# Six block ends of a streaming-encoder kernel: a semaphore barrier in place of one that drains GpSimd's descriptor queue

## The chip, the cores and the metric

The kernel runs on one core of one Trainium2 chip. The metric is the device time of one execution in microseconds (us); the time given is the median of several runs. The profile comes from one further execution, recorded by the hardware profiler. The engines are called as in the profile: PE is the matrix engine (PEld its weight loads), DVE the vector engine, ACT the scalar engine, POOL is GpSimd, SP the engine that mostly issues DMAs. A name with a q behind it (POOLq) is that engine's sequencer, which reads the engine's program, waits on semaphores and hands work to the engine.

## The reference, cut to what matters

One inference step of a one-layer encoder over 1024 prompt frames, 8 streams of 16 frames each and 16 meta tokens, model width 1024, all in float32:

```
p  = rms_norm(h, w_norm) @ w_in                      # all branch inputs and both gates
o_rec, state = hgrn2_scan(...)                       # recurrence, 4 heads of 128
o_att = attend(q, k, v, bias, valid, sinks)          # windowed attention, 8 heads of 64
h  = h + (sigmoid(ga) * (y_rec @ Wb_a) + sigmoid(gb) * (o_att @ Wb_b)) @ w_out
x  = rms_norm(h, w_norm_ffn)                         # router: best of 4 groups, best 2 of its 8 experts
h  = h + sum over the 2 chosen experts of weight * (silu(x @ wg[e]) * (x @ wu[e])) @ wd[e]
```

It returns the new h for prompt and streams, and the new caches and states.

## The kernel before, in words

The program is six blocks, one after the other: `project` (the input projection), `recur` (the recurrence, with part of the gates), `attend` (attention, with the rest of the gates), `merge` (the branch and output products, the residual, the router and the placing of tokens into expert slots), `experts` (24 units, each three quarters of one expert's slots and a quarter of a shared one's, with their three weight matrices of 2 MB each streamed in), and `overflow` (experts with more tokens than slots; with this data it finds none, so each engine only reads the count and skips).

In each block every engine has a program of its own, written in one function per engine. Within a block the engines wait for each other by semaphores alone. At the end of a block each engine runs a DRAIN, tells POOL by a semaphore that it has arrived, and waits until POOL releases all. These instructions have the line of the function that opens the block, and are called a barrier here: L133 ends `project`, L450 `recur`, L1054 `attend`, L1675 `merge`, L2069 `experts`, L2331 `overflow`. The fourth barrier is L1675, the fifth L2069.

What POOL issues as DMAs, in order of the program:

- `recur`: one load of a table (L615), whose semaphore POOL waits on at the block's end. A second kind of line on POOL is `pool.drain()`, a DRAIN written in the block's own program (L649 here).
- `attend`: the load of `wg` (L1211), two memsets, an explicit `pool.drain()` (L1215), then the loads of `wb` (L1220) and `wb1` (L1234, the last thing POOL does).
- `merge`: 18 indirect scatters of a token number and weight into the slot table `tab` (L1818, two for each of nine token tiles). After the sixteenth, POOL clears `xs` (L1822) and has an explicit `pool.drain()` (L1823). At the end come two indirect gathers of token rows, for the first two units (L1827): `xs[0]`, counted by semaphore `s_xs[0]`, then `xs[1]`, by `s_xs[1]`.
- `experts`: 22 more gathers (L2138), and for each of 24 units two indirect scatters that add the unit's rows to `y_prompt` (L2146) and `y_sample` (L2149), 48 in all. The last two are the last thing that POOL does; `s_add` counts them.
- `overflow`: none with this data.

PE begins `experts` with the transposes of unit 0 (L2281), which wait for `s_xs[0]` alone. SP's weight loads of that block wait for PE's products (`s_g`, `s_u`, `s_d`), so they follow PE. POOL's program in `overflow` is

```
            pool.memset(tick[:, :], 0.0)      # L2402
            pool.drain()                      # L2403
            each(pool, body)                  # L2358: read the count, skip
            pool.wait_ge(T.s_add, 32 * UNITS)
```

In `overflow` ACT loads its function table (L2409), copies one column, drains (L2412) and reads the count; DVE first clears `vxs` (L2435).

Of the kernel before, what the change touches and what calls it, by code (L numbers as in the profile page):

```python
# [130 lines left out]
def project(nc, A, T, ps):  # L131

    with ExitStack() as ctx:  # L133
# [54 lines left out]

        T.used = [s_eye, s_vec, s_keep, s_rstd, s_xs, s_xt, s_xn, s_job, s_exp, s_f, s_kin, s_ln, s_save, s_tb, s_rv, s_vd] + x_in + w_in + s_free

        block = ctx.enter_context(nc.Block())

        @block.sync
        def _(sp):
# [253 lines left out]
def recur(nc, A, T, ps):  # L448

    with ExitStack() as ctx:  # L450
# [87 lines left out]
        T.used_r = [s_const, s_mk, s_eb, s_dl, s_dle, s_qe, s_kc, s_kd, s_kt, s_kdn, s_dd, s_e, s_qk, s_lv, s_m, s_ma, s_o, s_su,  # L538
                    s_s, s_sq, s_ss, s_r, s_y, s_yt, s_mx, s_out, s_zw, s_st, s_qm, s_vm, s_so, s_sn, s_sw, s_wgt, s_hg, s_he,
                    s_sg, s_gj, s_ge, s_gs, s_gw] + s_xt  # L540
        block = ctx.enter_context(nc.Block())

        def later(i, n):

# [507 lines left out]
def attend(nc, A, T, ps):  # L1052

    with ExitStack() as ctx:  # L1054
# [82 lines left out]
        s_sv = m.sem("a_sv")  # L1137
        s_sk = m.sem("a_sk")
        s_ss = m.sem("a_ss")
        block = ctx.enter_context(nc.Block())  # L1140

        @block.sync
        def _(sp):
# [526 lines left out]
def merge(nc, A, T, ps):  # L1670
# [4 lines left out]
    with ExitStack() as ctx:  # L1675
# [72 lines left out]
        s_ox = m.sem("m_ox")  # L1748
        s_sc = m.sem("m_sc")
        s_ix = m.sem("m_ix")  # L1750
        block = ctx.enter_context(nc.Block())
        STEPS = NT + 3
        here = lambda t: 0 <= t < NT
        rank_expert = T.tab.rearrange("(r e) c -> r e c", e=NE)
# [310 lines left out]
def experts(nc, A, T, ps):  # L2065
# [3 lines left out]
    with ExitStack() as ctx:  # L2069
# [31 lines left out]
        s_y = m.sem("e_y")  # L2101
        s_add = T.s_add
        s_cnt = m.sem("e_cnt")
        block = ctx.enter_context(nc.Block())
        here = lambda u: 0 <= u < UNITS
        own = lambda u: unit_experts(u)[0]
        shared = lambda g: unit_experts(3 * g)[1]
# [221 lines left out]
def overflow(nc, A, T, ps):  # L2329

    with ExitStack() as ctx:  # L2331
# [20 lines left out]
        s_dve = m.sem("v_dve")  # L2352
        s_act = m.sem("v_act")
        s_add = m.sem("v_add")
        block = ctx.enter_context(nc.Block())

        def each(eng, body):
            n = eng.value_load(T.n_over[0:1, 0:1], min_val=0, max_val=OVER)  # L2358
# [143 lines left out]
def program(nc, A):  # L2502
    with ExitStack() as ctx:
# [48 lines left out]
        with ExitStack() as mix:  # L2552
            m = Memory(nc, mix)
            T.akv = m.sb("akv", [P, MT + 1, 4 * HD])
            T.aq = m.sb("aq", [P, NT, AH * HD])
            with ExitStack() as rec:
                m = Memory(nc, rec)
                T.wmixT = m.sb("wmixT", [P, KC])
                T.lb = m.sb("lb", [P, H])
                T.oml = m.sb("oml", [P, H])  # L2560
                T.v = m.sb("v", [P, MT + 1, HW])
                T.qT = m.sb("qT", [P, NT, HW])
                T.kT = m.sb("kT", [P, MT + 1, HW])
                T.bT = m.sb("bT", [P, MT + 1, HW])
                T.whg = nc.alloc_sbuf_tensor_at("whg", [P, KC, HW], F32, offset=212960)
                project(nc, A, T, ps)
                recur(nc, A, T, ps)
            m = Memory(nc, mix)
            T.hole = m.sb("hole", [P, KC, 512])
            T.wb = m.sb("wb", [P, KC, 512])  # L2570
            T.s_wb = m.sem("wb_in")
            attend(nc, A, T, ps)
            merge(nc, A, T, ps)
        experts(nc, A, T, ps)
        overflow(nc, A, T, ps)


# [64 lines left out]
```

How the kernel before makes its waits and increments, by code:

```python
        @block.sync  # L193
# [1 line left out]
            def load_x(t):  # L195
                src = A.x_prompt[0, t * P:(t + 1) * P, :] if t < PT else (
                    A.x_sample.rearrange("b s d -> (b s) d") if t == ST else A.meta_tokens)
                if t >= XS:
                    sp.wait_ge(s_xt, t - XS + 1)
                sp.dma_start(xbuf[0:rows(t), t % XS, :], src).then_inc(x_in[t % XS], 16)
# [1 line left out]
            def load_w(b):  # L202
                _, c0, n = blocks[b]
                if b >= 2:
                    sp.wait_ge(s_job, ends[b - 2])
                for u in (2 * b, 2 * b + 1):
                    k0 = KC // 2 * (u % 2)
                    sp.dma_start(wslot[u % 4][:, :, 0:n],
                                 A.w_in[0].rearrange("(k p) n -> p k n", p=P)[:, k0:k0 + KC // 2, c0:c0 + n]
                                 ).then_inc(w_in[u % 4], 16)
# [12 lines left out]
            for b in range(1, len(blocks)):  # L223
                load_w(b)
                if b == 3:
                    sp.dma_start(T.whg[:, :, :], A.w_in[0].rearrange("(k p) n -> p k n", p=P)[:, :, C_HG:C_HG + HW]).then_inc(T.s_whg, 16)
                if b == 2:
                    sp.wait_ge(s_rv, 2)
                    sp.dma_start(T.relv_dram.rearrange("o (h n) -> (o h) n", h=AH), relv[:, :]).then_inc(s_vd, 16)
                    sp.wait_ge(s_vd, 16)
# [8 lines left out]
                                     T.xnT[:, :, t * P:(t + 1) * P]).then_inc(s_save, 16)  # L239
            sp.wait_ge(s_save, 16 * NT)
            sp.wait_ge(s_vd, 32)
```

## Time and profile before

| what | value |
|---|---|
| device time, median of 3 runs | 1792.91 us (1790.47 to 1793.58) |
| span of the profiled execution, first to last instruction | 1795.1 us |
| device time of the profiled execution itself | not recorded apart from its span |
| PE busy | 1651.7 us, 92% |
| DVE, ACT, POOL busy | 501.5, 485.9, 201.8 us |
| mean granted PE clock | 0.969 |
| HBM read and written | 279.05 and 54.20 MB |

The span is one execution's, so it is compared with its own parts; it lies 2.2 us, or 0.12%, above the median of the runs. Lines such as L1675 are those of the kernel's source. In the answers about one line, durations are in nanoseconds as least, median and largest, followed by the start of the first and last in us.

### The profile page before, as it was taken

Reading aid. Unit: us, or ns where it says so; the run is one execution under the profiler, and the core shown is the slowest. Engines: PE = TensorE matmul, PEld = TensorE weight load, DVE = VectorE, ACT = ScalarE, POOL = GpSimd, SP = SyncE. Lnnn points to the kernel's source line nnn. Section 1 sums busy time; section 2 is a strip of 40 time slices with the busy share of each in tenths; the row PEclk is TensorE's granted clock in tenths of the full one; section 3 lists DMA queues with packets and bytes.
Section 4 is the critical chain, followed back from the end, with each engine's and each line's share of the span. In section 5 each row is a group of like instructions: output and inputs, shape, how many; then the busy total and the mean of one; then the engine's idle time right before and its main releaser. Section 6 shows DMA issues by size and latency. Waiting matters only on the chain. (4 is left out here: it accounts for less than half of the span.)

```text
span 1795.1 us, 26431 instructions
## 1 busy us (share of the span) xinstructions
PE 1651.7 (92%) x10427; PEld 777.6 (43%) x10427; DVE 501.5 (28%) x1168; ACT 485.9 (27%) x1146; POOL 201.8 (11%) x185
## 2 busy tenths in 40 slices
PE   7999999888889799999969999958999999999996
PEld 3545664455455355555524554432333333333331
DVE  2111300766764233333213324331211111111110
ACT  2255211465643344444201010001111111111111
POOL 0000000222222000000000000020111112111112
PEclk9999999899999899999889999978999999999998
DMA  4513100210037311010282221365999999999983
GB/s 142 165 61 106 47 0 25 91 37 29 24 103 237 97 42 47 29 58 18 102 321 82 94 82 66 150 231 192 375 366 385 405 377 393 406 400 387 408 324 74
DMA packets 84724, 313.21 MB, mean 174 GB/s; under 512 B 20280, under 2 KB 44000, under 8 KB 71024
## 3 DMA queue, kind: packets, MB, share of 16 engines
q1 hardware_dynamic: 62928, 231.44, 34.0%
q10 hardware_dynamic: 9136, 54.85, 7.5%
q0 software_dynamic: 12560, 25.52, 5.4%
q8 instruction: 71, 1.16, 0.3%
q14 instruction: 29, 0.24, 0.0%
HBM read 279.05 MB, written 54.20 MB: 186 GB/s over the span
## 5 line engine op out<-in xcount | busy, mean ns | idle before, releaser
L2273 PE MATMUL ps<-ed,hT 128*32 128x512 f32 x1152 | 171.0, 597 | 7.5 <-DMA fd<-w_expert_down 5.9
L2273 PE MATMUL ps<-eg,xsT 128*32 128x512 f32 x1152 | 172.7, 602 | 4.5 <-DVE hid L2220 3.2
L2273 PE MATMUL ps<-eu,xsT 128*32 128x512 f32 x1152 | 169.6, 593 | 7.0 <-DMA fu<-w_expert_up 7.0
L1540 PE MATMUL ps<-wg,xt 128*128 128x512 f32 x384 | 174.0, 600 | 0.0
L2273 PE MATMUL ps<-fg,xsT 128*32 128x512 f32 x384 | 172.3, 602 | 0.0
L2273 PE MATMUL ps<-fd,hT 128*32 128x512 f32 x384 | 170.7, 598 | 0.0
L2273 PE MATMUL ps<-fu,xsT 128*32 128x512 f32 x384 | 169.3, 594 | 0.0
L2208 DVE TENSOR_TENSOR xsT<-ps,wnT 128x512 f32<-128x512 f32 x48 | 30.9, 686 | 459.3 <-PE ps L2281 459.3
L284 PE MATMUL ps<-wbuf,wide 128*128 128x512 f32 (+1 forms) x360 | 145.1, 558 | 3.2 <-DMA wbuf<-w_in 2.7
L2015 PE MATMUL ps<-wo,mgT 128*128 128x512 f32 x288 | 127.2, 595 | 2.8 <-DVE o_lg L1923 2.8
L2171 ACT ACTIVATE ys<-ps,slots 128x512 f32<-128x512 f32 x48 | 30.4, 684 | 326.9 <-PE ps L2273 284.5
L2001 PE MATMUL ps<-wb,wide 128*128 128x512 f32 x256 | 113.5, 596 | 1.8 <-PEq L1054 1.8
L1540 PEld LDWEIGHTS ps<-wg,xt 128*128 128x128 f32 x384 | 70.1, 191 | 83.6 <-issue 83.6
L2273 PEld LDWEIGHTS ps<-eg,xsT 128*32 128x32 f32 x1152 | 50.6, 112 | 119.0 <-issue 117.2
L284 PEld LDWEIGHTS ps<-wbuf,wide 128*128 128x128 f32 x360 | 68.5, 193 | 71.3 <-issue 68.7
L272 PE MATMUL ps<-wide,wbuf 128*128 128x512 f32 (+1 forms) x288 | 96.5, 491 | 0.0
L2273 PEld LDWEIGHTS ps<-ed,hT 128*32 128x32 f32 x1152 | 47.6, 110 | 112.0 <-issue 110.2
L2273 PEld LDWEIGHTS ps<-eu,xsT 128*32 128x32 f32 x1152 | 47.1, 110 | 110.4 <-issue 110.4
L2015 PEld LDWEIGHTS ps<-wo,mgT 128*128 128x128 f32 x288 | 53.5, 190 | 65.0 <-issue 61.2
L2001 PEld LDWEIGHTS ps<-wb,wide 128*128 128x128 f32 x256 | 48.4, 192 | 59.5 <-issue 59.5
L936 PE MATMUL ps<-whg,wide 128*128 128x512 f32 x144 | 72.9, 629 | 0.0
L2146 POOL DMA_INDIRECT y_prompt<-ys,idx x24 | 38.0, 1584 | 297.2 <-DMA y_sample<-ys,l_idx 210.4
(343 smaller groups left out, 2206.6 us busy)
## 6 DMA issues: line engine op xcount, KB each, us to landing
eg<-w_expert_gate SPq DMA_DIRECT2D x23, 2048.0 KB, 18.5
eu<-w_expert_up SPq DMA_DIRECT2D x23, 2048.0 KB, 17.5
ed<-w_expert_down SPq DMA_DIRECT2D x23, 2048.0 KB, 17.6
fg<-w_expert_gate ACTq DMA_DIRECT2D x7, 2048.0 KB, 18.4
fu<-w_expert_up ACTq DMA_DIRECT2D x7, 2048.0 KB, 15.9
fd<-w_expert_down ACTq DMA_DIRECT2D x7, 2048.0 KB, 15.8
gt<-g_dram SPq DMA_DIRECT2D x9, 1024.0 KB, 5.7
wbuf<-w_in SPq DMA_DIRECT2D x7, 1024.0 KB, 7.4
```

The source lines that it names most:

```text
L272: last = pe.matmul(bank[:, 0:tn], w(k)[:, a * P:(a + 1) * P], T.xnT[:, k, t0:t0 + tn], start=(k == 0), stop=(k == KC - 1))
L284: last = pe.matmul(bank[0:rows(a), 0:n], T.xnT[:, k, c0:c1], w(k)[:, 0:n], start=(k == 0), stop=(k == KC - 1))
L936: mm = pe.matmul(psh[:, :], XK(b, k), whg[:, k, :], start=(k == 0), stop=(k == KC - 1))
L1540: mm = pe.matmul(ps[2 + (n + j) % 2][:, :], x, wg[j][:, k, :], start=(k == 0), stop=(k == KC - 1))
L2001: last = pe.matmul(ps[2 * c + g][:, :], T.mixT[:, t, kk * P:(kk + 1) * P], wb[c][:, kk, :], start=(k == 0), stop=(k == H - 1))
L2015: last = pe.matmul(ps[6 + c][:, :], mgT[:, k * P:(k + 1) * P], wo[:, k, c * 512:c * 512 + 512], start=(k == 0), stop=(k == KC - 1))
L2146: pool.indirect_dma_start(out=A.y_prompt[0], out_offset=bass.IndirectOffsetOnAxis(ap=T.idx[:, u:u + 1].bitcast(U32), axis=0), in_=ys[:, u ...
L2171: act.activation(ys[:, u % 2, c * 512:c * 512 + 512], ps[2 + c][:, :], ACT.Copy, scale=T.slots[:, u, 1:2])
L2208: last = dve.tensor_tensor(xsT[:, u % 2, c * 512:c * 512 + 512].rearrange("p (k n) -> p k n", n=P), ps[4 + c][:, :].rearrange("p (k n) -> ...
L2273: last = pe.matmul(bank[c, :], rows[:, c], mine if q < 3 else other, start=start, stop=stop)
```

## The change

Each of the six blocks is opened with an argument that changes its end. The engines other than POOL still run a plain DRAIN; the meeting of the five is made by semaphore instructions alone, and POOL has no DRAIN in it. The explicit `pool.drain()` lines in the blocks' own programs stay. Nothing else differs.

```diff
-        block = ctx.enter_context(nc.Block())
+        block = ctx.enter_context(nc.Block(no_gpsimd_drain=True))
```

The same line is changed in `project`, `recur`, `attend`, `merge`, `experts` and `overflow`.

## Rows read from the trace of the kernel before

**Rows 1.** The page: the profiled execution.
```profile
span 1795.1 us, 26431 instructions
```

**Rows 2.** Busy time by stretch, `experts`: length, busy by engine, granted clock, DMA share, GB/s.
```profile
1214.90:1792.30 577.40, 546.69 (x4898) 184.04 (x4898) 78.31 (x120) 87.74 (x146) 98.69 (x71) 0.98 0.90 349
```

**Rows 3.** The lines of the first and third barrier: durations in ns, start in us.
```profile
L133 POOLq EVENT_SEMAPHORE  x2: 17/17/17, 308.4 to 308.5; - x2
...
L133 ACTq DRAIN  x1: 614/614/614, 307.8 to 307.8; - x1
...
L1054 POOLq DRAIN  x1: 8792/8792/8792, 853.4 to 853.4; - x1
...
L1054 ACTq DRAIN  x1: 1512/1512/1512, 892.7 to 892.7; - x1
```

**Rows 4.** The line of the fourth barrier, between `merge` and `experts`.
```profile
L1675 POOLq EVENT_SEMAPHORE  x2: 17/17/17, 1214.4 to 1214.8; - x2
...
L1675 DVEq DRAIN  x1: 19/19/19, 1207.0 to 1207.0; - x1
L1675 POOLq DRAIN  x1: 6275/6275/6275, 1208.0 to 1208.0; - x1
```

**Rows 5.** The two gathers of L1827: the first's landing, then both's.
```profile
DMA to landing us min/median/max: 4.3/4.3/4.3
...
L1827 POOL DMA_INDIRECT xs<-x_dram,idx x2: 1008/1030/1053, 1207.7 to 1209.1; - x2
...
DMA to landing us min/median/max: 4.3/4.7/5.0
```

**Rows 6.** Instructions in order of time: start, duration, engine, line, operation.
```profile
565.78 1.00 POOL L1211 DMA_DIRECT2D wg<-w_in  x1 [14.58 <-POOLq L450]
...
1190.57 1.60 POOL L1818 DMA_INDIRECT tab<-o_pair,o_dest  x1 [0.30 <-issue]
1190.69 1.35 DVE L1916 TENSOR_SCALAR xo<-hr,o_rs 128x1024 f32<-128x1024 f32 x1
...
1214.92 1.94 PE L2281 MATMUL ps<-eye,xs 128*128 128x128 f32 x8 [16.27 <-PEq L1675]
...
1792.58 0.91 DVE L2435 MEMSET vxs<- 128x1024 f32 x1 [26.04 <-PEq L2069]
```

**Rows 7.** Granted clock in the first microseconds of `experts`, columns as in rows 2.
```profile
1220.00:1222.00 2.00, 2.00 (x16) 0.54 (x12) 0.00 (x0) 0.00 (x0) 0.00 (x0) 0.52 0.31 125
```

**Rows 8.** Explicit drains on POOL, each with the landing of the DMA before it.
```profile
L1215 POOLq DRAIN  x1: 9174/9174/9174, 565.8 to 565.8; - x1
...
DMA to landing us min/median/max: 9.1/9.1/9.1
...
L1823 POOLq DRAIN  x1: 9321/9321/9321, 1189.1 to 1189.1; - x1
...
DMA to landing us min/median/max: 7.1/7.1/7.1
```

**Rows 9.** The fifth barrier's drain on POOL and the last scatter with its landing.
```profile
L2069 POOLq DRAIN  x1: 9002/9002/9002, 1783.1 to 1783.1; - x1
...
L2149 POOL DMA_INDIRECT y_sample<-ys,l_idx x1: 1553/1553/1553, 1784.6 to 1784.6; - x1
...
DMA to landing us min/median/max: 4.5/4.5/4.5
```

**Rows 10.** `overflow`: POOL's explicit drain and the arrivals at the last barrier.
```profile
L2403 POOLq DRAIN  x1: 171/171/171, 1792.3 to 1792.3; - x1
...
L2331 POOLq DRAIN  x1: 53/53/53, 1793.6 to 1793.6; - x1
...
L2331 ACTq DRAIN  x1: 14/14/14, 1794.8 to 1794.8; - x1
```

**Rows 11.** What PE waited for from 1214 us to the end: total, times, longest.
```profile
PE ps L2273 <- DMA fu<-w_expert_up: 7.0, 5, 2.7
PE ps L2273 <- DMA fd<-w_expert_down: 5.9, 4, 2.6
```

More of the change, by code:

```diff
@@ L540, in recur @@
                     s_sg, s_gj, s_ge, s_gs, s_gw] + s_xt
-        block = ctx.enter_context(nc.Block())
+        block = ctx.enter_context(nc.Block(no_gpsimd_drain=True))
         def later(i, n):
@@ L1139, in attend @@
         s_ss = m.sem("a_ss")
-        block = ctx.enter_context(nc.Block())
+        block = ctx.enter_context(nc.Block(no_gpsimd_drain=True))
         @block.sync
@@ L1750, in merge @@
         s_ix = m.sem("m_ix")
-        block = ctx.enter_context(nc.Block())
+        block = ctx.enter_context(nc.Block(no_gpsimd_drain=True))
         STEPS = NT + 3
@@ L2103, in experts @@
         s_cnt = m.sem("e_cnt")
-        block = ctx.enter_context(nc.Block())
+        block = ctx.enter_context(nc.Block(no_gpsimd_drain=True))
         here = lambda u: 0 <= u < UNITS
@@ L2354, in overflow @@
         s_add = m.sem("v_add")
-        block = ctx.enter_context(nc.Block())
+        block = ctx.enter_context(nc.Block(no_gpsimd_drain=True))
         def each(eng, body):
```

## The prediction

> **What bounds the kernel now.** I read the page first: PE is busy for most of the span of 1795.1 us [rows 1], so a barrier can be worth something only where PE, or the end of the program, stands behind it. The view of busy time by stretch then says what stage follows the dearest barrier: `experts`, 577.4 us long with PE busy 546.69 of them and the DMA engines at 0.90 [rows 2]. Whoever starts that stage earlier moves all of it, if neither the clock nor the weight stream takes it back. After that I asked for the line of each barrier. It shows each engine's DRAIN, and POOL's two semaphore instructions, the first of which follows the last arrival and the second of which releases all. The question at each is who arrives last.
>
> **The change part by part.**
>
> *Barriers one to three.* They are of one pattern. At the first, ACT's drain ends at 307.8 + 0.61 = 308.4 and POOL's two semaphore instructions stand at 308.4 and 308.5 [rows 3]; POOL itself had been idle. At the third, POOL's drain is long, 8.79 us from 853.4, as it sits behind a 2 MB load, but it is over at 862.2, while ACT arrives at 892.7 + 1.51 = 894.2 [rows 3]. The second is alike, with SP last. So the drains that go here lie wholly beside other engines' work (32 us more of it at the third): worth 0, and at most their own tail, should that work ever end first. What the change adds is unknown, as no row shows a barrier of semaphore instructions alone. From below: nothing, as the number of hops may stay the same, and the hop that rows show is 0.1 us [rows 3]. From above: at the fourth barrier POOL's two semaphore instructions stand 0.4 us apart [rows 4]; if the new form cost that at each of six, it is 2.4 us. A gain of more than that one hop of 0.1 us each is excluded, since the release still has to follow the last arrival. The instructions are 17 ns each [rows 3], which is near the low end, so I take a loss of 0.03 us each, 0.2 us in all.
>
> *Fourth barrier.* Here POOL is last. DVE has arrived at 1207.0, but POOL's drain runs from 1208.0 for 6.275 us to 1214.3, the release is at 1214.8 [rows 4], and PE's first matmul at 1214.92 [rows 6]. The drain holds for the two gathers: they are issued at 1207.7 and 1209.1, the first lands after 4.3 us and the second after 5.0 us [rows 5], at 1212.0 and 1214.1, and the drain ends 0.2 us later. PE needs the first alone. POOL's sequencer got to its drain at 1208.0, while the first gather was still being issued (1.05 us from 1207.7), so a semaphore instruction in the drain's place can be sent at about 1208.0; by then all others have arrived. ACT's table load and the small load that SP issues then fall into PE's wait. The next thing late is `s_xs[0]`, at 1212.0, plus a hop of 0.1: PE starts at 1212.1 rather than 1214.9, a gain of 2.8 us. Bounds: if it had to wait for the second gather too, it would start at 1214.1 + 0.1 and gain 0.7 us; if the hop costs nothing, 2.9 us. I take 2.8, as the semaphore that PE waits on counts the first gather alone. `xs[1]`, at 1214.1, is due only after unit 0's first products. POOL's own next gather, SP's loads and ACT's loads all wait for PE, so they come 2.8 us earlier too, and behind POOL's queue nothing is held.
>
> What a drain on POOL counts shows in the rows: it ended 0.2 us after the second gather's landing [rows 4, 5], and the explicit one at L1215 ended at 565.8 + 9.17 = 574.97, just behind a load issued at 565.78 that landed 9.1 us later [rows 6, 8]. The Trainium skill (PSUM — Partial Sum Buffer, Engine vs sequencer instructions) says that an increment by a sequencer instruction can fire while earlier work is still in flight, and that a drain waits until the engine is idle. The trace agrees with the second half (574.97) and no run here shows the first; by that rule the new barrier opens at 1208.0, and if it did not hold, POOL's arrival would wait for the second gather's issue to end at 1209.1 + 1.0 = 1210.1. Both are ahead of 1212.0, so the sum is the same.
>
> *Fifth barrier and the end.* The last scatter is issued at 1784.6 and lands 4.5 us later, at 1789.1, but POOL's drain lasts from 1783.1 for 9.0 us, to 1792.1 [rows 9]. It outlives the landing by 3.0 us. Why matters, because `overflow` has an explicit drain on POOL at L2403, 0.17 us long now [rows 10], which stays. Compare what each drain had behind it since the last one: L1215 one DMA, 0.1 us past the landing; L1675 four (two scatters, two gathers), 0.2 us; L1823 sixteen, 1189.1 + 9.32 = 1198.4 against 1190.57 + 7.1 = 1197.7 [rows 6, 8], 0.7 us; L2069 seventy (22 gathers, 48 scatters), 3.0 us. That is about 0.043 us for each DMA issued since the last drain, an estimate from these rows. So I expect the cost to move, not go: with the fifth barrier open early, L2403 becomes the drain that waits for the last scatters, and it has 74 DMAs behind it, since the fourth barrier no longer clears four: 3.0 + 4 x 0.043 = 3.2 us past the landing. (L1823 likewise has 18, 0.1 us more; it lies beside DVE's routing of the last token tile, for which POOL's next scatter waits, and without that cover it costs the 0.1.)
>
> What does get hidden is what came after the release in `overflow`: ACT's table load, its copy and the reading of the count, which made ACT the last arrival at 1794.8 [rows 10]. They now run under the scatters. POOL's own chain stays behind L2403: from that drain's end, 1792.3 + 0.17, to its arrival, 1793.6 + 0.05 [rows 10], 1.2 us, and 0.2 us from the last arrival to the end, as now (1794.8 to 1795.1). Before: from landing to end 1795.1 - 1789.1 = 6.0 us. After: 3.2 + 1.2 + 0.2 = 4.6 us. Gain 1.4 us. Bounds: with L2403 not waiting for anything, POOL only waits for `s_add` at the landing: 0.3 us to the end, gain 5.7. From below, if DVE's memset (0.91 us), now released in the midst of the scatters' issue, held them for all its length, gain 0.5. I take 1.4, as both explicit drains that followed DMAs did wait for them.
>
> *Sum.* 2.8 + 1.4 - 0.2 = 4.0 us: span 1795.1 - 4.0 = 1791.1. That span is 2.2 us above the median of the runs, so for the median 1792.9 - 4.0 = **1788.9 us**, 0.22% faster. The ends of all terms: 2.9 + 5.7 - 0 = 8.6 us at best (1784.3), 0.7 + 0.5 - 2.4 = a loss of 1.2 us at worst (1794.1). 0.2%, 3.6 us, is about what a measurement of this kernel can tell from no change; the forecast stands just beyond it.
>
> **The rivals.**
>
> *A. The start's gain is taken back* (chance 0.12). PE restarts at half clock, and the granted clock is 0.52 still from 1220 to 1222 [rows 7]. If the clock rose at the same moment as before rather than after the same work, 2.8 us of early work would be done at half speed and half the gain stay: 1.4 + 1.4 - 0.2 = 2.6, 1790.3 us. Against it: the stretch before the rise holds the transposes and some twenty matmuls, work that moves with PE.
>
> *B. The scatters' issue is held* (0.10). In `merge` one scatter took 1.60 us to issue, where a gather took 1.0 to 1.05 [rows 5], while DVE ran a 1.35 us operation [rows 6]. If the memset of `vxs` does this to the scatter issued beside it: 0.6 us later, 1789.5 us; at most 0.9. The Trainium skill (SBUF — State Buffer, SBUF: two separate sides) says that DVE in a 2-port mode locks GpSimd out of the shared port, so that it can't write descriptors. The slow scatter agrees; that the memset is of that kind no run here shows.
>
> *C. L2403 does not wait* (0.06). Then the tail's whole 5.7 is gained: 2.8 + 5.7 - 0.2 = 8.3, 1784.6 us. For it: the drain is 0.17 us now, but with nothing left behind it. Against it: L1215 and L1823.
>
> *D. Nothing happens* (0.05). POOL's arrival is still held until its DMAs have landed, by an instruction that takes the drain's place. Then 1792.9.
>
> *E. Slower* (0.07). The weight stream is at 0.90 of the DMA engines, and PE waits 12.9 us in nine waits of up to 2.7 us for `fu` and `fd` [rows 2, 11]. These come from SP's and ACT's queues, paced by different products; moved start times of POOL's gathers against them could make more waits. From 4.0 us more (three more such waits of half length) the gain is gone; if they doubled, 1788.9 + 12.9 = 1801.8 us. For it: the share of 0.90. Against it: every load of the stage hangs on PE, so all should move as one.
>
> **How the numbers follow.** The forecast's own case has the rest, 0.60, between 1787.5 and 1790. The range takes in the main case, A and B, 0.82 in all, that is 1787.5 to 1790.3, with 1.3 and 1.5 us more at the ends, some half of what the three runs spread (1790.47 to 1793.58): 1786.2 to 1791.8. Faster by over 0.2% (below 1789.3): two thirds of the main case, since its centre is only 0.4 us beyond the bound, C, and some of B: 0.50. Slower by over 0.2%: most of E, 0.05. Within: 0.45.
>
> **What would show it.** In the changed profile POOL should have no DRAIN at the six barrier lines; L1675's releases at 1208 and PE's first L2281 at 1212.1, right after the first gather's landing; the length from there to the last scatter unchanged within 1 us; L2403's drain some 9 us long, ending about 3 us past the last landing; POOL, not ACT, last at the end. I am wrong if PE starts L2281 only past 1214, if the stretch from L2281 to the last scatter grows, or if L2403 is short.

## The result, and the profile after

| comparison | before, median us | changed, median us | ratio, 95% interval |
|---|---|---|---|
| the measurement that the prediction is held to, 7 runs each | 1790.47 (1787.63 to 1793.86) | 1784.15 (1781.36 to 1786.79) | 0.996 [0.9951, 0.997] |

The changed kernel is faster by 6.3 us where 4.0 were forecast, and its time of 1784.15 us lies 2.05 us below the stated range, and just below the best case of its sum (1784.3). The ratios in this document are those on record; they differ by up to 0.0005 from what the two medians give. The profiled execution of after has a span of 1784.9 us and took 1786.79 us in all, so the time of an execution is its span and about 1.9 us. By that rule the profiled execution of before, with its span of 1795.1 [rows 1], took some 1797 us: near the longest of its kernel (1798.0 over 95 runs), which matters below.

**The fourth barrier.** The line of L1675 after, as in [rows 4], and the instructions in order of time around it, as in [rows 6]:

```profile
L1675 POOLq EVENT_SEMAPHORE  x2: 17/17/17, 1210.0 to 1210.0; - x2
...
L1675 DVEq DRAIN  x1: 19/19/19, 1208.9 to 1208.9; - x1
```

```profile
1209.63 1.05 POOL L1827 DMA_INDIRECT xs<-x_dram,idx  x1 [5.55 <-DVEq L1992]
1210.16 1.28 ACT L2164 ACT_TABLE_LOAD   x1 [10.96 <-PEq L1675]
...
1210.98 1.01 POOL L1827 DMA_INDIRECT xs<-x_dram,idx  x1 [0.30 <-issue]
...
1214.03 1.97 PE L2281 MATMUL ps<-eye,xs 128*128 128x128 f32 x8 [13.30 <-DMA xs<-x_dram,idx]
```

POOL has no DRAIN on the line any more. Its two semaphore instructions stand at 1210.0, after DVE's drain and in the midst of the first gather's issue, and ACT starts its table load at 1210.16, when the second gather is not even issued. What released PE is now named as the DMA of `xs`, not the barrier. From the first gather's issue to PE's first matmul it is 1214.03 - 1209.63 = 4.40 us, where it was 1214.92 - 1207.71 = 7.21: 2.81 us less.

**Barriers one and three.** Their lines after, as in [rows 3]:

```profile
L133 POOLq EVENT_SEMAPHORE  x2: 17/17/17, 307.5 to 307.6; - x2
...
L133 ACTq DRAIN  x1: 614/614/614, 306.8 to 306.8; - x1
```

```profile
L1054 POOLq EVENT_SEMAPHORE  x2: 17/17/17, 893.7 to 893.8; - x2
...
L1054 ACTq DRAIN  x1: 1512/1512/1512, 892.1 to 892.1; - x1
```

ACT's drain still ends just ahead of the release (306.8 + 0.61 = 307.4, release 307.6; 892.1 + 1.51 = 893.6, release 893.8), so nothing was won, and the hop is as it was within 0.1 us.

**The tail.** POOL's explicit drain, which lasted 171 ns [rows 10], then the arrivals at the last barrier, then the tail in order of time:

```profile
L2403 POOLq DRAIN  x1: 9307/9307/9307, 1774.2 to 1774.2; - x1
```

```profile
L2331 POOLq EVENT_SEMAPHORE  x2: 17/17/17, 1784.7 to 1784.8; - x2
...
L2331 ACTq DRAIN  x1: 14/14/14, 1777.6 to 1777.6; - x1
```

```profile
1772.93 1.55 POOL L2146 DMA_INDIRECT y_prompt<-ys,idx  x1 [5.87 <-ACTq L2172]
1774.19 1.28 ACT L2409 ACT_TABLE_LOAD   x1 [2.15 <-PEq L2069]
...
1774.48 0.91 DVE L2435 MEMSET vxs<- 128x1024 f32 x1 [17.85 <-PEq L2069]
1774.79 1.55 POOL L2149 DMA_INDIRECT y_sample<-ys,l_idx  x1 [0.31 <-issue]
...
1775.76 0.70 POOL L2402 MEMSET vtick<- 128x1 f32 x1
```

The fifth barrier's wait of 9.0 us [rows 9] has turned up at L2403, 9.3 us long, as forecast. It ends at 1783.5, and POOL is last at the end. The others had arrived by 1777.6. What was not forecast is the landing of the last scatter. The DMAs of the 6.4 us from the last scatter's issue, first after, then before (packets of the queue, MB, share of the engines; last the issue and its landing):

```profile
q0 software_dynamic: 288, 0.35, 38.4%
q8 instruction: 1, 0.02, 0.9%
q14 instruction: 1, 0.01, 0.3%
issues: line engine op xcount, KB each, median us to landing
y_sample<-ys,l_idx POOLq DMA_INDIRECT x1, 5.6
```

```profile
q0 software_dynamic: 288, 0.35, 38.1%
issues: line engine op xcount, KB each, median us to landing
y_sample<-ys,l_idx POOLq DMA_INDIRECT x1, 4.5
```

The same 288 packets of the scatters land 1.1 us later, and two instruction fetches (queues of the kind `instruction`) now lie among them. The scatter to `y_prompt`, issued 1.9 us ahead, is not later: it lands 5.5 to 5.9 us after its issue in all 17 traces of the study. From the last scatter's issue to the end it is 1784.9 - 1774.79 = 10.1 us, where it was 10.5: 0.4 us less, not 1.4.

**The stages.** What PE waited for in `experts`, as in [rows 11]:

```profile
PE ps L2273 <- DMA fu<-w_expert_up: 3.6, 4, 1.0
...
PE ps L2273 <- DMA fd<-w_expert_down: 2.4, 4, 1.3
```

That is 6.0 us instead of 12.9. The table has the length of each stage in eight of the 17 traces of this study, worked out from the starts of the instructions at its ends (us). "To gather" is `merge` up to the first gather's issue, "opening" from there to PE's first L2281, "experts" from there to the last scatter's issue, "tail" from there to the end.

| kernel | project | recur | attend | to gather | opening | experts | tail | span |
|---|---|---|---|---|---|---|---|---|
| before, first profile | 308.6 | 256.6 | 329.2 | 313.3 | 7.21 | 569.7 | 10.49 | 1795.1 |
| before again | 308.1 | 258.7 | 329.4 | 313.0 | 7.37 | 561.6 | 10.49 | 1788.6 |
| fourth only | 307.3 | 258.0 | 327.8 | 315.9 | 4.44 | 560.9 | 10.63 | 1784.9 |
| blocks 1, 2, 3, 6 | 308.9 | 256.4 | 329.6 | 312.9 | 7.21 | 561.3 | 10.68 | 1787.0 |
| all but fourth | 308.9 | 256.6 | 329.3 | 312.9 | 7.09 | 562.9 | 9.78 | 1787.5 |
| all six (after) | 307.7 | 258.1 | 328.0 | 315.8 | 4.40 | 560.8 | 10.11 | 1784.9 |
| all six, second | 308.2 | 256.3 | 328.8 | 313.1 | 4.29 | 560.5 | 10.20 | 1781.4 |
| all six, third | 307.8 | 256.2 | 329.0 | 313.1 | 4.26 | 560.7 | 10.25 | 1781.3 |

The opening and the tail follow the change, and so, by less, does `recur`. There PE waits 0.46 us for DVE ahead of one group of L989 in all five traces in which blocks 1 to 3 end as before, and in none of the twelve in which they have the new end (before, then blocks 1, 2, 3, 6):

```profile
536.26 0.46 PE L989 MATMUL ps<-qk 128*32 128x32 f32 x32 [0.46 <-DVEq L834]
```

```profile
536.34 0.46 PE L989 MATMUL ps<-qk 128*32 128x32 f32 x32
```

The middle of the stage, from the first DRAIN of L634 to the last, is 207.7 or 207.8 us long in the five and 207.3 or 207.4 in the twelve. In three of the five (fourth only, experiments 5 and 6), and in none of the twelve, the granted clock is also at its lower level for about 3 us just behind that place, and the rest of the stage lasts 23.9 us instead of 22.3 (fourth only, then blocks 1, 2, 3, 6, columns as in [rows 2]; the clock is the third number from the end):

```profile
537.00:540.00 3.00, 3.00 (x5) 1.14 (x4) 0.00 (x0) 2.78 (x8) 0.00 (x0) 0.50 1.06 401
```

```profile
539.10:542.10 3.00, 3.00 (x9) 1.33 (x8) 0.00 (x0) 2.87 (x8) 0.00 (x0) 1.00 1.05 399
```

No barrier stands at that place, and what removes the wait there isn't shown. The new ends bring more instructions (26449 in the trace instead of 26431), so the code behind them lies elsewhere; that this is the reason is a guess. The beginning of `recur` has two lengths as well (26.3 to 27.4 or 28.6 to 28.8 us), in kernels of both kinds.

`merge` up to the gather has one of two lengths (about 313.0 or 315.8) whatever the kernel. It is long in four of the 17 traces, and in these alone the clock is at its lower level near 1170 us (after, then all six, third):

```profile
1169.00:1172.00 3.00, 2.42 (x9) 2.10 (x10) 0.44 (x1) 0.44 (x1) 1.39 (x2) 0.50 1.01 431
```

```profile
1166.00:1169.00 3.00, 1.69 (x12) 1.36 (x11) 0.59 (x2) 1.22 (x4) 1.93 (x2) 1.00 1.02 437
```

`experts` was 8 us longer in the one profile that the prediction had to work from than in the second profile of the same kernel. A reader who subtracts the span of after from [rows 1] finds 10.2 us, and 9 of them are in `experts`, where no barrier changed anything.

### The profile page after: what moved, and what is told of

It is laid out like the page before. It is cut to its first block and busy times, and to the rows that moved or that the text cites. A ratio compares the mean times of both kernels' runs of the same rounds, so it can differ in the third digit from the quotient of the medians.

```text
span 1784.9 us, 26449 instructions
## 1 busy us (share of the span) xinstructions
PE 1648.0 (92%) x10427; PEld 775.3 (43%) x10427; DVE 501.6 (28%) x1168; ACT 486.0 (27%) x1146; POOL 201.9 (11%) x185
```

## The experiments

Unless told otherwise an experiment's edit is the argument of the block's opening, and each is compared with runs of the kernel before on the same chip, among which its own runs lie.

**1. The fourth barrier alone.** `merge` alone has the new end.

```diff
 # in merge
-        block = ctx.enter_context(nc.Block())
+        block = ctx.enter_context(nc.Block(no_gpsimd_drain=True))
```

> Only the block `merge` ends with the semaphore barrier. My sum: PE's first transposes of `experts` start right behind the first gather's landing, 2.8 us sooner after the gather's issue than in the kernel before, and nothing else changes: 2.8 us faster, ratio 0.9984. Rival W (opening this barrier early also shortens the stage `experts` itself, by fewer waits of PE on weight transfers): 5 us or more faster, ratio 0.997 or less. Rival N (the fourth barrier is worth nothing, the gain is elsewhere): ratio 1.000.

Measured: 1787.48 us (12 runs) against 1791.0 (29), ratio 0.9985 [0.9973, 0.9996]. That is 2.7 us (0.7 to 4.8) by the ratio and 3.5 by the medians, and its trace has the opening at 4.44 us. The forecast term of 2.8 stands. `experts` is 560.9 us long, as long as in kernels with the drain, so an early opening doesn't shorten it.

**2. All but the fourth.** The same line in the other five.

> All blocks but `merge` end with the semaphore barrier, so the gathers are still drained. My sum: 1.4 - 0.2 = 1.2 us faster, ratio 0.9993; by the tail as the changed kernel's trace has it (10.1 us from the last scatter's issue to the end, after 10.5 before) only 0.4 us, ratio 0.9998. Rival W': the other five hold what the sum missed, 3 us or more, ratio 0.998 or less.

Measured: 1788.52 us (12 runs), ratio 0.9991 [0.9978, 1.0003], a gain of 1.6 us that could be 3.9 or a loss of 0.5: the forecasts of 1.2 and 0.4 us aren't told apart by it. The opening is back at 7.09 us, and the tail is 9.8.

**3. All six, beside their parts.** The changed kernel itself.

> The changed kernel again, beside its parts on one chip. If its first measurement was typical, ratio 0.9965; if part of that was the spread between executions, 0.9975 to 0.998, as the sum of the two parts. The stretch from PE's first transposes of `experts` to the last scatter's issue was 569.7 us in the trace before and 560.8 in the changed one: if that is spread between executions, it falls anywhere between these two here.

Measured: 1785.82 us (12 runs), ratio 0.9974 [0.996, 0.9988], 4.7 us. The parts of experiments 1 and 2 add up: by the means of the runs on this chip 3.1 and 1.8 against 4.8 for all six, each uncertain by 1.6 to 1.9 us (95%). No interaction is needed.

**4. The other four.** Blocks 1, 2, 3 and 6 alone.

> The semaphore barrier at `project`, `recur`, `attend` and `overflow` alone, where GpSimd is never the last to arrive. My sum: a loss of 0.03 us each, 0.1 us in all, ratio 1.000. Rival: these four hold part of the gain, 1 us or more, ratio 0.9994 or less. Its trace also gives one more length of the stretch from PE's first transposes of `experts` to the last scatter's issue with the fourth barrier's drain in place: about 561 to 563 us if the 569.7 of the kernel before was an outlier, near 569 if the drain lengthens the stage.

Measured: 1789.05 us (11 runs) against 1789.36 (23), ratio 0.9997 [0.9988, 1.0006]. No effect shows, which was the forecast, but the interval leaves room for a gain of 2.1 us or a loss of 1.1.

**5. An extra drain two units ahead of the end.** The kernel before, with all its barriers, and one more wait and drain on POOL, at which all its DMAs have landed.

```diff
             def accumulate(u):
+                if u == UNITS - 2:
+                    pool.wait_ge(s_add, 32 * u)
+                    pool.drain()
                 pool.wait_ge(s_y, u + 1)
```

> The kernel before, with one more drain on GpSimd in `experts`, ahead of the scatters of unit 22 and behind the landing of those before, where GpSimd has some 6 us or more of idle time. Theory of the count (a drain takes about 0.043 us past the last landing for each DMA issued since the last drain): the new drain takes the 3 us in idle time, the fifth barrier's drain has only 4 DMAs behind it and ends 0.2 us past the landing; the tail from the last scatter's issue to the end falls from 10.5 to 7.7 us, ratio 0.9985. Rival (the 3 us belong to scatters that add, whose writes finish later than their semaphore says): the fifth barrier's drain still ends 3 us past the landing, ratio 1.000.

Measured: the extra drain, then the fifth barrier's:

```profile
L2145 POOLq DRAIN  x1: 5434/5434/5434, 1760.6 to 1760.6; - x1
```

```profile
L2069 POOLq DRAIN  x1: 6364/6364/6364, 1775.1 to 1775.1; - x1
```

With 66 DMAs behind it and none in flight a drain lasted 5.4 us. The barrier's own, which then had few behind it, ended at 1781.5, 0.2 us past the landing and not 3. So what outlived the landing in [rows 9] belongs to the number of DMAs since the last drain. The tail fell to 7.8 us (7.7 forecast). The extra drain held the scatters of unit 22 back: the first was issued 2.5 us behind ACT's last write of its rows, where it is 0.8 in the second profile of before, and the last unit's waited for their landing, 1.2 us instead of 0.8. So the trace leaves some 2.3 us of gain, but the time was 1788.41 (10 runs), ratio 0.9997 [0.9984, 1.001]: the forecast ratio of 0.9985 is just inside the interval, and no gain is shown by the times.

**6. Three extra drains.** The same with `if u in (10, 20, 22)`.

> The kernel before with three more drains on GpSimd in `experts`, each behind the landing of all earlier scatters: ahead of the scatters of units 10, 20 and 22. One more drain at unit 22 alone took 5.43 us with 66 DMAs behind it, all landed: 0.082 us for each. Count theory: here the drain at 20 has 29 DMAs behind it (9 gathers, 20 scatters) and takes 2.4 us, the one at 22 has 4 and takes 0.3 to 0.4 us. Rival (a drain costs a fixed 3 to 5 us whatever is behind it): all near 5 us. The drain at 10 also waits for a gather in flight and may hold the scatters by up to 20 us, so the kernel's own time says nothing.

Measured: (least, median and largest of the three in ns)

```profile
L2145 POOLq DRAIN  x3: 364/2406/7540, 1503.0 to 1764.1; - x3
```

The one with 4 DMAs behind it lasted 0.36 us, the one with 29 lasted 2.41 (the longest also waited for a gather). With 5.43 for 66 this is 0.082 or 0.083 us for each DMA and next to no fixed part. A fixed cost is out. The rate doesn't hang on how busy the DMA engines are. The stretch of the drain with 29 in this trace had them at 0.96, that of experiment 5's drain with 66 at 0.00 (columns as in [rows 2], the DMA share before the last):

```profile
1746.50:1749.00 2.50, 2.50 (x28) 0.93 (x24) 0.00 (x0) 1.26 (x2) 0.00 (x0) 1.00 0.96 387
```

```profile
1760.60:1766.00 5.40, 3.87 (x36) 1.23 (x32) 0.00 (x0) 1.85 (x3) 0.00 (x0) 1.00 0.00 0
```

One run, 1788.4 us against 1787.83.

**7. All six, without a drain in `overflow`'s path.** POOL's memset and drain stand inside the body that is skipped.

```diff
             def body(j):
+                pool.memset(tick[:, :], 0.0)
+                pool.drain()
                 pool.wait_ge(s_dve, 3 * j + 1)
...
-            pool.memset(tick[:, :], 0.0)
-            pool.drain()
             each(pool, body)
```

> All six barriers, and the explicit clearing and drain at the start of GpSimd's program in `overflow` are moved into its loop body, which this data does not enter. Theory of the moved drain: the wait that the fifth barrier lost sits in that drain; without it GpSimd has read the count while the scatters fly and arrives as soon as they have landed, so the end comes 0.5 us past the landing of the last scatter in place of about 4.5, and the kernel is 4 us faster than with six barriers alone, ratio about 0.9945 to 0.9955 against before. Rival: the time past the landing belongs to the scatters (their writes finish later than their semaphore says) and something else at the end waits for it: no faster than with six barriers alone.

Measured: 1783.22 us (6 runs) against 1791.0, ratio 0.9956 [0.9939, 0.9973]. The tail fell from 10.2 to 6.3 us, and the last scatter still landed after 5.9 us. What followed the landing was the drain's, and is gone with it; the later landing is not. In this trace the opening lasted 5.3 us, not 4.3: the first gather landed only 5.3 us after its issue, and PE started with it.

**8. All six, without DVE's memset.** `vxs` is cleared inside the skipped body.

```diff
-            dve.memset(xs[:, :], 0.0)
-
             def body(j):
+                dve.memset(xs[:, :], 0.0)
```

> All six barriers, and VectorE's clearing of `vxs` is moved into the loop body of `overflow`, which this data does not enter. With the fifth barrier open early, the last scatter took 5.6 us from issue to landing in place of 4.5. If the clearing (0.91 us, now beside the scatters' issue) does that, the landing comes back to 4.5 to 4.7 and the time falls by 1 us; if not, it stays at 5.6.

Measured: 1783.81 us (4 runs) against 1789.36, ratio 0.9963 [0.9949, 0.9978]. The last scatter took 1.55 us to issue and 5.6 to land, with the memset or without, so rival B had no part in it.

**9. Both moved.** The edits of 7 and 8 together.

> All six barriers, with both the explicit drain of GpSimd and the clearing of `vxs` in `overflow` moved into the loop body that this data does not enter. Expected if both theories hold: landing 4.6 us after issue, end 0.4 us past it; tail of 5.0 us where the kernel before has 10.5, and 2.8 us at the fourth barrier: 8.3 us faster, ratio 0.9954. If the clearing does nothing to the landing: 7.0 us, ratio 0.9961.

Measured: 1780.03 us (6 runs) against 1789.36, ratio 0.9952 [0.9939, 0.9965]. It is the fastest of the study, 9.3 us below the median of before by these medians, and its interval says 6 to 11. POOL reads the count while the scatters fly:

```profile
L2358 POOLq TENSOR_LOAD <-n_over x1: 506/506/506, 1771.1 to 1771.1; - x1
```

**10. ACT waits first.** As 7, and ACT waits for the last scatters ahead of its table load.

```diff
         def _(act):
+            act.wait_ge(T.s_add, 32 * UNITS)
             act.preload_act_table_set("natural_log_exp_and_others")
```

> As the run in which all four wait, but ScalarE alone waits ahead of its table load; the other three go on at once. Landing after 4.5 to 4.7 us if the table load is what holds the scatter back, else 5.6 to 5.9.

Measured: landing after 5.6 us with both fetches beside it, one run of 1783.77 us. ACT's work alone isn't the cause.

**11. All but POOL wait first.** As 7, with that wait at the start of ACT's, DVE's, PE's and SP's programs.

> All six barriers, GpSimd's explicit drain of `overflow` moved into the loop body, and the other four engines each wait for the last scatters' semaphore before they do anything in `overflow`. The last scatter has landed 5.6 to 5.9 us after its issue wherever the fifth barrier was open, 4.5 to 4.7 where it was not, and moving VectorE's clearing did not change it. If what the other engines do at the start of `overflow` (table load, code, reading the count) holds it back, it lands after 4.5 to 4.7 us here; if it is GpSimd's own part, 5.6 to 5.9.

Measured: landing after 5.0 us, one run of 1783.1 us. The DMAs of the 6.4 us from its issue:

```profile
q0 software_dynamic: 288, 0.35, 39.5%
issues: line engine op xcount, KB each, median us to landing
y_sample<-ys,l_idx POOLq DMA_INDIRECT x1, 5.0
```

The two instruction fetches now come 2 us after the landing, and half of the delay is gone.

**12. POOL alone waits first.** All six, and the wait ahead of POOL's memset and drain.

```diff
+            pool.wait_ge(T.s_add, 32 * UNITS)
             pool.memset(tick[:, :], 0.0)
             pool.drain()
```

> All six, and POOL waits for the last scatters at the start of the overflow block, ahead of its memset and drain. If it is POOL's own memset or drain beside the scatters that makes the last one land after 5.5 to 5.9 us rather than 4.5, it lands after 4.5 to 4.7 here; if other engines or the program's next block do it, 5.5 to 5.9 as with all six. L2403's drain then starts at the landing; by 0.083 us for each of 74 DMAs, walked from there, it lasts about 6.1 us and the end comes 7.5 to 8 us after the landing; if the walk runs beside the wait anyway, 3.1 us after it as before.

Measured: landing after 5.8 us with both fetches beside it, so POOL's memset and drain are not what delays it. The drain, which started at the landing:

```profile
L2404 POOLq DRAIN  x1: 3722/3722/3722, 1777.6 to 1777.6; - x1
```

That is 0.050 us for each of 74 DMAs, not the 0.083 (6.1 us) that was expected from experiments 5 and 6. The DMA engines stood idle here, but so they did beside the drain with 66 DMAs in experiment 5. There PE was at work and here it wasn't:

```profile
1777.60:1781.40 3.80, 0.00 (x0) 0.00 (x0) 0.00 (x0) 0.00 (x0) 0.10 (x1) 0.50 0.00 0
```

Whether that, or the place in the program, makes the two rates isn't shown. One run, 1784.59 us.

**13. All five wait first.** The same, with the wait in the four other programs too.

> All six, and all five engines wait for the last scatters at the start of the overflow block, POOL ahead of its memset and drain. Nothing at all of the overflow block then runs beside the scatters. If some work of that block delays the landing, it is back at 4.5 to 4.7 us; if it is the open barrier itself (POOL's queue going on to its next instruction instead of standing in a drain), it stays at 5.5 or more. The drain as in the run where POOL alone waits.

Measured: landing after 4.4 us with no fetch ahead of it, as with a drain in the barrier; the drain again 3722 ns. With nothing of the next block beside it, the scatter lands as before. One run, 1791.0 us; its `experts` was 566.4 us long, PE having waited 11.4 us for `fu` and `fd`, so the time says nothing of the edit.

**14. The kernel before against itself.**

> The kernel before, unchanged, timed against itself. If an interval of these comparisons means what it says, the ratio holds 1.000 and the two medians lie within 1 us. If runs of one kernel spread by more than that, the ratio will be off by 0.001 or more, and the first measurement's 0.996 must be read with that beside it. Its trace says whether the length from PE's first L2281 to the last scatter, 569.7 us in the first profile of before and 560.5 to 563.5 in every other trace, belongs to the kernel before (then 569 again) or to that one execution (then 561 to 564). Expected: 561 to 564, fourth barrier's first gather to PE 7.1 to 7.2 us, last scatter to the end 10.5 us.

Measured: 1790.84 us (12 runs) against 1789.65 (23), ratio 1.0004 [0.9993, 1.0016]. The method gives no difference where there is none, within 0.12%. Its trace is the second row of the table: opening 7.37, `experts` 561.6 and PE's waits back at 6.0 us without any change:

```profile
PE ps L2273 <- DMA fu<-w_expert_up: 3.2, 4, 1.1
PE ps L2273 <- DMA fd<-w_expert_down: 2.8, 4, 1.1
```

**15. All six once more.**

> All six barriers without the drain, once more, against the same runs of before. By the stages of the traces (2.8 us at the fourth barrier, 0.4 to 0.6 us at the tail) the ratio is 0.998 (-3.3 us); by the mean over all 19 runs so far against 59 of before 0.9972 (-5.1 us); by the first measurement 0.996 (-6.3 us).

Measured: 1784.71 us (12 runs) against 1789.65, ratio 0.9976 [0.9965, 0.9987], 4.3 us. By their medians the three measurements of one change gave 6.3, 5.2 and 4.9 us (by their ratios 7.2, 4.7 and 4.3). All runs together, 95 of before and 31 of all six, have means of 1790.4 and 1785.4 us: 5.0 us, uncertain by 1.1 (95%).

## Why the prediction was right in part of its mechanism and wrong in its number

*Barriers one to three, and the sixth: right at their own lines, but not behind them.* At the barriers nothing was won or lost but a hop at most. The prediction put these blocks at a loss of 0.2 us and excluded a gain of more than a hop of 0.1 us each. The traces show `recur` 0.4 us shorter in its middle in all twelve, and without the 1.6 us at the lower clock that three of the other five had: 0.4 + 0.6 x 1.6 = 1.4 us on average, an estimate from these few traces. The times of experiment 4 (0.5 us by the ratio, between a loss of 1.1 and a gain of 2.1) neither show nor exclude it, and its cause is open. So this term had the wrong sign in the traces, and its bound was too narrow.

*Fourth barrier: right, in mechanism and size.* 2.8 us forecast, 2.81 in the trace, 2.7 (0.7 to 4.8) in the times of experiment 1. The opening is 7.1 to 7.4 us long in the six traces with the drain and 4.2 to 4.4 in those without, but for the 5.3 of experiment 7. The second gather holds nobody, as argued from `s_xs[0]`. The rule of the Trainium skill (PSUM — Partial Sum Buffer, Engine vs sequencer instructions), that an increment by the sequencer can fire while earlier work is in flight, had no row then; the release at 1210.0, with the first gather in issue until 1210.7, now shows it.

*The tail: the step that failed on its own terms.* It had three parts. That L2403 takes the wait over was right, and so was its end, 3.2 us past the landing forecast and 3.1 measured (1774.79 + 5.6 = 1780.4; 1774.2 + 9.3 = 1783.5). That what follows the release is hidden was right too. But the sum held the landing fixed at 4.5 us behind the issue, without a reason, and it went to 5.5 to 5.9 in every kernel in which PE, SP and DVE went on into `overflow` while the scatter was under way. Of the forecast 1.4 us it ate 1.1, and the tail gave 0.2 to 0.4 against both profiles of before (0.7 in experiment 2). That is under the term's lower bound, 0.5, which was worked out for another cause, DVE's memset, and experiment 8 rules that cause out. In 17 traces the landing goes with the fetches of instructions: 5.5 to 5.9 us in the nine with two fetches beside the scatters, 4.4 to 4.7 in seven without, 5.0 in experiment 11, which has none either. Experiments 10 to 13, one trace each, show that the delay goes when nothing of the new block runs beside the scatter, that about half of it stays when POOL alone goes on, that a wait of POOL alone doesn't mend it, and that ACT's wait alone doesn't. Whether the fetch is what delays the landing, or something else that those engines do, isn't shown, as the fetch can't be moved by itself.

*The rate per DMA: right for a drain that has to wait.* The forecast 0.043 us was taken from how far four drains outlived a landing. Wherever a drain had to wait for a DMA, it outlived the last landing by the same time in all traces, to within 0.02 us: by 0.20 us with 4 DMAs behind them, 0.69 with 16, 0.79 with 18, 2.90 with 70 and 3.06 with 74 (L1675, L1823, L2069 and L2403), whether that landing came 4.5 or 5.8 us after the issue: 0.041 to 0.050 us each. So L1823 did become 0.1 us longer once the third barrier no longer cleared two. A drain that finds everything landed costs more: 0.050 us each in experiments 12 and 13, and 0.082 or 0.083 in 5 and 6. That a part of the drain's own work is done while it waits is the reading that fits. A reading in which all of it is done in order at 0.083 from the end of the issue fitted the kernel before and experiment 1, but would end the drain of experiment 15 at 1778.7, where it ended at 1779.9.

*The base and the range: the step that missed by most.* The time was written as 1792.9 - 4.0, from a median of three runs. The same kernel gave 1790.47 beside the result, and over 95 runs 1789.95 (1784.9 to 1798.0). So 2.4 of the 4.75 us between forecast and result are the base. The other 2.3 are the difference of 6.3 against 4.0, of which the pooled runs leave 1.0 and put 1.3 on the spread of that measurement. The range was widened by some half of what three runs spread, about 1.5 us, where runs of one kernel spread over 13 and the medians of seven to 29 runs over 1.6. As a ratio the forecast was 0.9978, outside the first interval, inside the two later ones.

*The rivals.* A has fallen: the clock didn't take the start's gain back. In the 2 us that begin 5.1 us behind PE's start it stood at 0.77 after, where the same stretch of before had 0.52 [rows 7], which is its lower level of 1.2 GHz for all but a moment (at 2.4 GHz the share is 1):

```profile
1219.13:1221.13 2.00, 2.00 (x20) 0.57 (x16) 0.00 (x0) 0.00 (x0) 0.00 (x0) 0.77 0.29 109
```

The whole stretch at the lower level around the fourth barrier lasts 30.7 us in the six traces in which it drains and 27.3 in ten of the eleven in which it doesn't (30.7 in experiment 7's, whose gather landed late). B fell by experiment 8, C by L2403's 9.3 us, D by experiment 1. E's waits went the other way between the first two profiles (12.9 to 6.0 us), and experiment 14 shows that they do so without a change.

*What stays open.* The traces give 2.8 us at the opening, 0.2 to 0.4 at the tail and 0.4 in the middle of `recur`, 3.4 to 3.6 in all, and the runs 5.0 (3.9 to 6.1). With the stretch at the lower clock in `recur`, on average 1.0 us by the estimate above, it is 4.4 to 4.6, which lies within what the runs say. But a trace is one execution, and whether the timed runs of before really have that stretch so much more often was not tested.

## What to carry to other kernels

A drain on GpSimd waits for its last DMA, and lasts on behind that by some 0.04 us for each DMA since the last drain (0.05 to 0.08 each where nothing is left to wait for). So look for the next drain before counting the removal of one as a gain: here the tail paid 0.2 to 0.4 us until the explicit one went as well (6.3 us of tail instead of 10.2). Where the barrier that is opened early is followed by a wait on data, the gain is what the drain waited for beyond that data: here the second gather, 2.8 us. Before you forecast a few us of 1790, take the base from more than three runs, and compare two profiles of one kernel stage by stage: a single one had 8 us in a stage that no edit touched. Look at the stages ahead of the edit's main effect too: one of them moved by 0.4 us, and in some executions by 2.

## What the runs showed of the hardware that was not expected

- A drain with every DMA landed still lasts: 364 ns for 4, 2406 for 29 and 5434 for 66, with the DMA engines busy (29) or idle (66), and 3722 for 74, twice to the nanosecond, with PE and the DMA engines idle. One that has to wait outlives the landing by 0.20 us for 4, 2.90 for 70 and 3.06 for 74.
- An indirect scatter of the same 288 packets (with its twin) lands 4.4 to 4.7 us after its issue in the seven traces in which the other engines stand, and 5.5 to 5.9 in the nine in which they go on into a new block and its instructions are fetched.
- POOL's memset of one column lasts 0.70 us beside the issue of a scatter and 0.10 alone (1775.76, against 98 ns in experiment 12).
- `merge` up to its first gather lasts about 313.0 or 315.8 us, by execution and not by kernel, and the longer one goes with 3 us more at a granted clock of 0.50. In `recur` such a stretch, worth 1.6 us, came in three of five traces with the old ends of blocks 1 to 3 and in none of twelve with the new.
